# Router logits of the last expert layer from sums over the fifth norm's centred tiles, a turned gather, and the last norm's two sums taken together

**Trace summary.** The page is one execution under the profiler, slowest core; times in us unless marked ns, Lnnn a source line. Parts: engine busy times, 40 slices in busy tenths (PEclk is TensorE's granted clock), DMA queues, the critical chain, the costliest instruction groups (busy, mean ns, idle before and its releaser), DMA issues.

```text
span 2186.9 us, 26285 instructions
## 1 busy us (share of the span) xinstructions
PE 1967.7 (90%) x10356; PEld 1198.2 (55%) x10356; DVE 787.3 (36%) x1327; ACT 536.8 (25%) x927; POOL 239.0 (11%) x177
## 2 busy tenths in 40 slices
PE   8899999999998889999999998888979798888887
PEld 6777897785544467879878443333323242333333
DVE  5556454355343447559845101010111020010103
ACT  6666563231222235211224100000000000000002
POOL 2751520001111120004300000000000000000000
PEclk9899999989999999999998999999999999999999
DMA  6542441087999963222226599999999999999994
GB/s 264 193 193 77 189 146 51 1 306 294 423 422 422 414 264 117 101 78 77 78 80 248 244 412 422 413 421 416 419 419 416 421 413 422 413 422 414 421 416 175
DMA packets 123677, 630.72 MB, mean 288 GB/s; under 512 B 11691, under 2 KB 28459, under 8 KB 68940
## 3 DMA queue, kind: packets, MB, share of 16 engines
q1 hardware_dynamic: 109068, 598.65, 67.8%
q10 hardware_dynamic: 11136, 18.61, 2.3%
q0 software_dynamic: 3392, 12.32, 1.5%
HBM read 608.83 MB, written 20.71 MB: 288 GB/s over the span
## 4 chain that ended last, share of the span: by engine, by line
PE 53%; DMA 29%; ACT 6%; DVE 6%; issue 3%; SPq 2%; POOL 1%; ACTq 0%; DVEq 0%; POOLq 0%
PE psum L867 51%; DMA arena<-in_w 14%; DMA ring<-in_w 9%; DMA ring<-in_moe 4%; PE psum L865 2%; SPq L574 2%; ACT arena L1656 1%; DVE weights_low L2038 1%; ACT weights_high L1615 1%; ACT arena L1597 1%; DVE arena L2046 1%; DMA arena<-in_stream 1%; DVE arena L2038 1%; DMA arena<-y_places,place_of 1%; ACT ring L1656 1%
## 5 line engine op out<-in xcount | busy, mean ns | idle before, releaser
L867 PE MATMUL psum<-ring,arena 128*64 128x512 f32 x3048 | 685.1, 597 | 89.9 <-DMA ring<-in_w 58.4
L867 PEld LDWEIGHTS psum<-ring,arena 128*64 128x64 f32 x3048 | 239.3, 137 | 508.7 <-issue 503.5
L1597 ACT ACTIVATE arena<-psum 128x512 f32<-128x512 f32 (+2 forms) x197 | 107.8, 561 | 1007.8 <-PE psum L867 972.0
L867 PE MATMUL psum<-arena 128*64 128x512 f32 (+6 forms) x1138 | 294.3, 558 | 52.0 <-DMA arena<-in_w 43.8
L867 PE MATMUL psum<-arena_low,weights_high 128*128 128x512 f32 (+1 forms) x704 | 248.7, 372 | 0.0
L867 PEld LDWEIGHTS psum<-arena 128*64 128x64 f32 (+2 forms) x1138 | 126.6, 157 | 217.5 <-issue 202.5
L867 PE MATMUL psum<-features_high_part,weights_high 128*128 128x512 f32 x576 | 228.0, 396 | 14.8 <-DVE weights_low L2038 12.1
L867 PE MATMUL psum<-features_high_part,weights_low 128*128 128x512 f32 x576 | 225.4, 391 | 0.0
L2038 DVE TENSOR_TENSOR arena<-psum,arena 128x512 f32<-128x512 f32 (+2 forms) x48 | 28.9, 602 | 376.2 <-PE psum L867 284.2
L2038 DVE TENSOR_TENSOR weights_low<-ring,weights_high 128x2048 fp32r<-128x2048 f32 (+1 forms) x47 | 110.8, 2362 | 114.1 <-ACT weights_high L1615 110.4
L2046 DVE SCALAR_TENSOR_TENSOR arena<-psum,modp,arena 128x512 f32<-128x512 f32 x64 | 48.0, 751 | 259.6 <-PE psum L867 254.4
(11 more groups left out here) (272 smaller groups left out, 1882.1 us busy)
## 6 DMA issues: line engine op xcount, KB each, us to landing
ring<-in_w SPq DMA_DIRECT2D x288, 1024.0 KB, 23.5
arena<-in_w SPq DMA_DIRECT2D x96, 1024.0 KB, 26.0
ring<-in_moe SPq DMA_DIRECT2D x93, 1024.0 KB, 19.1
ring<-in_stream SPq DMA_DIRECT2D x53, 1024.0 KB, 6.2
arena<-in_stream SPq DMA_DIRECT2D x16, 1024.0 KB, 4.8
in_spectra<-ring ACTq DMA_DIRECT2D x8, 1024.0 KB
ring<-in_spectra SPq DMA_DIRECT2D x8, 1024.0 KB, 5.9
y_places<-arena ACTq DMA_DIRECT2D x15, 512.0 KB, 8.5
```

The costliest lines, as they stand in the source:

```text
L867: ins_ = pe.matmul(o, lhs, rhs, start=start, stop=stop)
L1597: bk.emptied.inc(act.activation(dst, o, func, **more))
```

**Starting point.**

| what | us |
|---|---|
| median of three runs | 2187.93 (2184.05 to 2188.58) |
| the profiled execution's own time | 2188.65 |
| its span | 2186.9 |
| PE busy | 1967.7 (90%) |
| DVE busy | 787.3 (36%) |
| ACT busy | 536.8 (25%) |
| POOL busy | 239.0 (11%) |

**Task.**

```python
x = _ln_affine(ALPHA * x + (1.0 + m_l[2]) * yl, ln_g[i, 0], ln_b[i, 0])     # fifth norm
hl = _modulate(x, m_l[3], m_l[4])                                          # sixth norm: eps 1e-6, then scale and shift
x = _ln_affine(ALPHA * x + (1.0 + m_l[5]) * _expert_choice_moe(hl, ...), ln_g[i, 1], ln_b[i, 1])   # last norm

def _expert_choice_moe(h, w_router, w1, w3, w2):        # 16 experts, each takes its best 64 tokens
    aff = jax.nn.softmax((h @ w_router).astype(F32), -1)
    gate, idx = lax.top_k(jnp.swapaxes(aff, 1, 2), cap)
    xe = h[bidx, idx]
    he = jax.nn.silu(jnp.einsum('becd,edf->becf', xe, w1)) * jnp.einsum('becd,edf->becf', xe, w3)
    ye = jnp.einsum('becf,efd->becd', he, w2) * gate[..., None]
    return jnp.zeros_like(h).at[bidx, idx].add(ye)
```

**Patch.** The sixth norm is no longer carried out tile by tile. Tables of the router's weights, gains and biases (`router_tables`, made before the hyena stage) let TensorE form, from the fifth norm's centred tiles and their squares, the sums from which the sixth norm's mean, its variance and the logits are worked out per token on small arrays. The fifth norm's tiles are multiplied by the root's rows on GpSimd instead of VectorE. The token rows that the gather reads are the fifth norm's output, transposed and normalised on the way out of PSUM. The gather takes them as weights, so that its result comes out turned, and the scale and shift are put on as it leaves PSUM. The arena's first two weight buffers no longer wait, and the other two wait for the fifth norm's output. In the last norm the sums of the tiles and of their squares run side by side, and the variance is the mean square less the squared mean. The counts of fillers change too.

```diff
-                    if name == "w1" and 2 * k + e == WHOLE:
-                        sp.wait_ge(s_lno, 5 * KD)
+                    if name == "w1" and 2 * k + e == WHOLE + 2:
+                        sp.wait_ge(s_lno, 4 * KD)
...
+    pool.wait_ge(s_ea, ROOT_ROWS + 1)
+    for k in range(KD):
+        pool.tensor_tensor(region(2)[:, k, :], region(2)[:, k, :], r_rows, ALU.mult).then_inc(s_lnm, 1)
...
+    o = begin(bk_d)
+    pe.wait_ge(s_abs, CHUNKS + 1)
+    mm(o[:, 0:1], mean_w[:], route[:, 5, 0:1], True, True)
+    mm(o[:, 0:1], mean_w[:], route[:, 5, 0:1], True, True, bk_d)
+    o = begin(bk_d)
+    keep_busy(o, 10)
+    pe.wait_ge(s_abs, CHUNKS + 2)
+    mm(o[:, 0:49], ones[:], route[:, 5, 8:57], True, True, bk_d)
...
-        keep_busy(begin_next(bk_d), 48 if t == 0 else 7)
+        keep_busy(begin_next(bk_d), 36 if t == 0 else 7)
...
-    layer_norm(region(2), region(3), lambda k: pe.wait_ge(s_res, k + 1))
-    layer_norm(x, region(3), lambda k: pe.wait_ge(s_lno, 3 * KD + k + 1),
-               lambda src, ready: token_means(src, ready, 4, 1))
-    router_logits(1, h2, lambda k: pe.wait_ge(s_lno, 4 * KD + k + 1), bk_d)
-    to_tokens(h2)
+    token_means(region(2), lambda k: pe.wait_ge(s_res, k + 1))
+    read(bk_d)
+    along_rows(ln_stat[:, 0, :])
+    keep_busy(begin(bk_a), 4)
+    sums = [begin(bk_d), begin_next(bk_d)]
+    for k in range(KD + 1):
+        if k < KD:
+            pe.wait_ge(s_lnc, KD * ln_no[0] + k + 1)
+            for t in range(ST):
+                mm(sums[0][32 * t:32 * t + 32, 0:P], tab[:, 0, k, :], region(2)[:, k, P * t:P * t + P], k == 0,
+                   k == KD - 1, bk_d if k == KD - 1 and t == ST - 1 else None)
+        if k:
+            pe.wait_ge(s_lnq, KD * ln_no[0] + k)
+            for t in range(ST):
+                mm(sums[1][32 * t:32 * t + 32, 0:P], tab[:, 1, k - 1, :], region(3)[:, k - 1, P * t:P * t + P],
+                   k == 1, k == KD, bk_d if k == KD and t == ST - 1 else None)
+    ln_no[0] += 1
+    o = begin(bk_d)
+    keep_busy(o, 3)
+    read(bk_d)
+    for n in range(2):
+        mm(o[:, P * n:P * n + P], token_sums[n], ident[:], True, True, bk_d if n else None, tr=True)
+    assert bk_a.filled.n == ROOT_ROWS, bk_a.filled.n
     o = begin(bk_a)
-    keep_busy(o, 2)
+    keep_busy(o, 8)
+    pe.wait_ge(s_rstd, HEADS + ln_no[0])
+    for t in range(ST):
+        pick = ident[:, 32 * t:32 * t + 1].broadcast_to([P, P])
+        mm(o[:, P * t:P * t + P], pick, ln_stat[:, 1, :], True, True, bk_a if t == ST - 1 else None)
+    o = begin(bk_d)
+    keep_busy(o, 18)
     pe.wait_ge(s_aff, 1)
     for t in range(ST):
         mm(o[0:NE, P * t:P * t + P], aff[:, t, 0:NE], ident[:], True, True,
-           bk_a if t == ST - 1 else None, tr=True)
-    note["aff_t"] = bk_a.filled.n
+           bk_d if t == ST - 1 else None, tr=True)
+    spare = begin(bk_d)
+    for half in range(2):
+        for t in range(ST):
+            o = begin(bk_a)
+            for n in range(4):
+                k = 4 * half + n
+                if t == 0:
+                    keep_busy(spare, 4 * half)
+                    pe.wait_ge(s_lno, 3 * KD + k + 1)
+                mm(o[:, P * n:P * n + P], x[:, k, P * t:P * t + P], ident[:], True, True,
+                   bk_a if n == 3 else None, tr=True)
+    note["h_rows"] = bk_a.filled.n
     o = begin(bk_d)
-    keep_busy(o, 58)
+    keep_busy(o, 48)
     pe.wait_ge(s_top, 1)
     for t in range(ST):
         mm(o[:, NE * t:NE * t + NE], mask_t[:, P * t:P * t + P], ident[0:NE, 0:NE], True, True,
...
     def gather():
-        for n in range(2):
+        for n in range(KD // 2):
             o = begin(bk_a)
-            for t in range(ST):
-                mm(o, onehot[:, t, :], h_tok[:, t, 512 * n:512 * n + 512], t == 0, t == ST - 1,
-                   bk_a if t == ST - 1 else None)
-        for n in range(2):
-            read(bk_a, 1)
-            o = begin(bk_a)
-            for j in range(4):
-                mm(o[:, P * j:P * j + P], x_sel[:, 0, 512 * n + P * j:512 * n + P * j + P], ident[:],
-                   True, True, bk_a if j == 3 else None, tr=True)
-    keep_busy(begin(bk_a), 5)
+            for j in range(2):
+                k = 2 * n + j
+                for t in range(ST):
+                    last = j == 1 and t == ST - 1
+                    mm(o[:, P * j:P * j + P], h_tok[:, t, P * k:P * k + P], onehot[:, t, :], t == 0,
+                       t == ST - 1, bk_a if last else None)
+    keep_busy(begin(bk_a), 9)
+    pe.wait_ge(s_ea, note["h_rows"])
     pe.wait_ge(s_oh, 1)
     gather()
...
-    layer_norm(x, region(3), summed)
+    note["moe2_end"] = bk_d.filled.n
+    note["stats"] = bk_a.filled.n
+    stats = [begin(bk_a), begin_next(bk_a)]
+    for k in range(KD + 1):
+        for n, (src, done) in enumerate(((x, k), (region(3), k - 1))):
+            if done in (-1, KD):
+                continue
+            if n == 0:
+                summed(done)
+            else:
+                pe.wait_ge(s_lnq, KD * ln_no[0] + done + 1)
+            for t in range(ST):
+                last = done == KD - 1 and t == ST - 1
+                mm(stats[n][32 * t:32 * t + 32, 0:P], mean_w[:, 0:32], src[:, done, P * t:P * t + P],
+                   done == 0, done == KD - 1, bk_a if last else None)
+    ln_no[0] += 1
+    along_rows(ln_stat[:, 0, :], lambda: pe.wait_ge(s_row, 4))
+    along_rows(ln_stat[:, 1, :], lambda: pe.wait_ge(s_rstd, HEADS + ln_no[0] + 2), 9)
...
-    whole(layer_norm(region(2), region(3), lambda k: vcol("ln_g2", k), lambda k: vcol("ln_b2", k), x))
-    whole(layer_norm(region(1), region(3), lambda k: modp[:, 32 + k:33 + k],
-                     lambda k: modc[:, 24 + k:25 + k], h2))
+    for k in range(KD):
+        act.wait_ge(s_lnc, KD * ln_no[0] + k + 1)
+        act.activation(region(3)[:, k, :], region(2)[:, k, :], ACT.Square).then_inc(s_lnq, 1)
+    act.activation(tiny[0:1, 0, 6:7], zero[0:1, :], ACT.Sqrt)
+    rstd(ln_stat[:, 1, :], ln_stat[:, 1, :])
+    rstd(of_token(1), of_token(0))
+    empty(take(), r_rows)
+    rstd(of_token(3), of_token(3))
+    act.activation(tiny[0:1, 0, 6:7], zero[0:1, :], ACT.Exp)
     act.wait_ge(s_r0, 1)
     act.activation(route[:, 0, :], route[:, 0, :], ACT.Exp).then_inc(s_r1, 1)
-    rows_of_tokens(h_tok)
-    o = take()
-    empty(o[0:NE, :], aff_t)
+    for k in range(KD):
+        act.wait_ge(s_lnm, KD * ln_no[0] + k + 1)
+        act.activation(x[:, k, :], region(2)[:, k, :], ACT.Identity, bias=vcol("ln_b2", k),
+                       scale=vcol("ln_g2", k)).then_inc(s_lno, 1)
+    ln_no[0] += 1
+    for half in range(2):
+        for t in range(ST):
+            empty(take(), h_tok[:, t, 512 * half:512 * half + 512], bias=of_token(4)[:, t:t + 1],
+                  scale=of_token(3)[:, t:t + 1])
     def gathered():
-        for n in range(2):
-            empty(take(), x_sel[:, 0, 512 * n:512 * n + 512])
-        for n in range(2):
+        for n in range(KD // 2):
             o = take()
-            empty(o.rearrange("p (k n) -> p k n", k=4), x_sel_t[:, 4 * n:4 * n + 4, :])
+            for j in range(2):
+                k = 2 * n + j
+                ins_ = act.activation(x_sel_t[:, k, :], o[:, P * j:P * j + P], ACT.Identity,
+                                      bias=modc[:, 24 + k:25 + k], scale=modp[:, 32 + k:33 + k])
+            bk.emptied.inc(ins_)
...
+    def router_tables():
+        gain, bias = [vec[:, VAT[name]:VAT[name] + KD] for name in ("ln_g2", "ln_b2")]
+        scale, shift, w = modp[:, 32:40], modc[:, 24:32], router[:, 1]
+        both, own = scratch[:, 0, 384:392], scratch[:, 0, 392:400]
+        parts = [scratch[:, 0, P * n:P * n + P].rearrange("p (k e) -> p k e", k=KD) for n in range(3)]
+        do(dve.memset(tab, 0.0))
+        do(tt(both, gain, scale, ALU.mult))
+        do(tt(parts[1], w, to_logits(scale), ALU.mult))
+        do(tt(parts[2], w, to_logits(shift), ALU.mult))
+        do(tt(own, bias, bias, ALU.mult))
+        after()
+        do(tt(parts[0], parts[1], to_logits(bias), ALU.mult))
+        do(dve.tensor_reduce(fixed[3], own, AX, ALU.add))
+        do(dve.tensor_reduce(fixed[1], parts[1].rearrange("p k e -> p e k"), AX, ALU.add))
+        do(dve.tensor_reduce(fixed[2], parts[2].rearrange("p k e -> p e k"), AX, ALU.add))
+        after()
+        dve.tensor_reduce(fixed[0], parts[0].rearrange("p k e -> p e k"), AX, ALU.add).then_inc(s_abs, 1)
+        do(tt(tab[:, 0, :, 0:NE], w, to_logits(both), ALU.mult))
+        do(ts(tab[:, 0, :, NE], gain, 1.0 / D, ALU.mult))
+        do(dve.memset(tab[:, 1, :, 0], 1.0 / D))
+        after()
+        do(tt(tab[:, 0, :, NE + 1], tab[:, 0, :, NE], bias, ALU.mult))
+        do(tt(tab[:, 1, :, 1], tab[:, 0, :, NE], gain, ALU.mult))
+        done(dve.tensor_copy(route[:, 5, 8:57], take()[:, 0:49]))
+        after_bank()
+        do(ts(fixed[3], fixed[3], 1.0 / D, ALU.mult, MOD_EPS, ALU.add))
...
+    b_at = VAT["ln_b2"]
```

(171 more changed lines are left out.)

**Outcome.** New time over old: 0.9861, so faster.

The changed kernel takes 2156.55 us (median of four runs, 2152.84 to 2156.75); the kernel before took 2185.99 us beside it. The ratio is 0.9861 with a 95% interval of [0.9843, 0.9879]: faster by 1.4%, a change clear of noise and smaller than 2%, where 2157 us had been forecast. The profiled execution spans 2154.8 us.

The account below looks back on a forecast made before the run. The prediction took one serial chain to bound the kernel from hyena projection to first expert product, and transfers to bound the experts. Its sum was 2187.9 - 27 (earlier product) - 4.5 (last norm) + 1 (tables) = 2157 us, range 2146 to 2167.

Parts of the forecast that it names:

- The end follows the first expert product one for one: Experts, bound by transfers with full buffers: bringing the first expert product forward brings the end forward, up to some 39 us.
- Without the sixth norm's rounds and the 512-token logits, the top 64 start at about 1157 us: Router: with new sums and some 25 small VectorE steps of about 0.2 us, the top 64 start there, against 1191.93.
- The fillers hold TensorE's queue beyond the masks: Before the gather: 48 fillers of 0.23 us hold TensorE's queue for 11 us, past the time when the masks stand.
- The gather costs as much as before, while its transposes and their evictions, 2 us, go: Gather ahead of the experts: about the 8.72 us of before, while transposes and evictions worth 2 us go.
- The gather at 1181 us, the first expert product at 1192: Router to experts: gather put at 1181 us, first expert product at about 1192 us, 27 us gained.
- The token rows were to be turned by 1168 us: Before the fillers: TensorE turns the token rows, waiting for GpSimd's eight multiplications and ScalarE, until about 1168 us.
- the 27 of the forecast's sum: Term for the first expert product coming earlier, at about 1192 us: 27 us gained out of 2187.9 us.
- The last norm gains 4.5 us: Last norm: the second round of sums, 5.89 us, leaves the chain, less one extra small step: 4.5 us.
- The tables cost 1 us in the first expert layer: First expert layer: the tables may delay its rows by 1 us.
- The rival: TensorE paces the pairs, and the eight-part gather loses 40 us: Pair loop: gather costs 5 us more in each of eight pairs, 40 lost against 31 gained, 2197 us; slower given 0.03.

**Why the prediction was right.**

The main cause of the measured outcome is that the first expert product comes earlier, and that the eight pairs of experts, paced by transfers, carry its shift to the end one for one. From the copy of the fifth norm's first mean to the first expert product the kernel took 80.20 us before and 52.25 us after: 27.95 us. From that product to the last pair's scatter it took 936.72 and 936.77 us. From the scatter to the end it took 30.34 and 26.50 us: 3.84 us. What brings the product forward is that the masks of the chosen tokens stand 33.8 us sooner after the first mean, now that the sixth norm's rounds, the 512-token logits and the waits for them are gone. No run put these back alone; the trace shows it. The earlier start of the arena's buffers was not tried alone either, but in both kernels all buffers were full and the transfers stood still before the product came. Up to the first mean the traces differ by 0.36 us. Together that is the 32.1 us between the spans of 2186.9 and 2154.8 us; the timed ratio of 0.9861 [0.9843, 0.9879] is worth 30 us.

- *The end follows the first expert product one for one.* Right, and shown in both directions. Fillers are products that nobody reads, 48 of them ahead of the transposes of the masks. With 40 fillers fewer ahead of the masks' transposes the product came 8.07 us earlier and the end 7.81 us (2146.15 us, ratio 0.9824); with 40 more it came 8.91 us later and the end 9.02 us (2163.9 us, ratio 0.9909). In the changed kernel the next transfer is issued 4.50 us after the product, at 1196.03 us, and the last weights arrive at 2123.74, 927.7 us later; before, it was also 927.7 us, from 1224.35 to 2152.01. With eight fillers the transfers stand still only from about 1179 to 1185 us, so a still earlier product could gain some 6 us at most, by an estimate from this trace.

- *Without the sixth norm's rounds and the 512-token logits, the top 64 start at about 1157 us.* Right: 1157.79 us. Counted from the first mean, the masks stand 33.3 us after it instead of 67.1.

- *The fillers hold TensorE's queue beyond the masks.* Right, and it is why only 28 of these 33.8 us arrive. The masks stand at 1172.55 us and are turned at 1180.67; with 8 fillers they were turned 0.06 us after they stood. 33.8 us, less the 8.1 that the fillers take, and the 2.2 us by which the way from the masks' transposes to the first expert product became shorter make the 27.95 (33.8 - 8.1 + 2.2, rounded).

- *The gather costs as much as before, while its transposes and their evictions, 2 us, go.* Right. From the masks' transposes to the first expert product it is 10.86 us against 13.10, and with the earlier gather put back alone the product came 2.30 us later. The products themselves are no cheaper: at a granted clock close to 1.00 the new ones took 7.31 us and the earlier ones, put back, 7.03. The 8.72 us of the kernel before were taken in part at a granted clock of 0.79 (1210 to 1215 us).

- *The gather at 1181 us, the first expert product at 1192.* The product came at 1191.53 us, but this is in part luck: two slips of some 2 us cancel. The gather started at 1183.1 us. The token rows were to be turned by 1168 us, with 11 us of fillers and some 2 us to the gather behind them; the fillers behind the token rows began at 1169.85 us, took 10.9 us, and 2.45 us after their end the gather began. The lateness lies in the token rows. TensorE, waiting for ScalarE and through it for GpSimd, was busy 0.20 us of the 3 us from 1160 to 1163, and from 1165 to 1167 us the granted clock was 0.50; 16 filler records among the transposes took 3.69 us, where eight took 1.06 us at a grant of 1.00 just behind. Against that, the forecast's own terms give 1190 us and not 1192: from the gather to the first expert product the kernel before took 10.93 us, and 2 us were to go. It took 8.4 us. (From 1219.84 to 1192 it is also 28 us and not the 27 of the forecast's sum.) The stretches of the changed kernel in which the clock fell, with span, then PE, PEld, DVE, ACT and POOL busy, granted clock, DMA share, GB/s:

```profile
1157.00:1163.00 6.00, 2.43 (x18) 1.79 (x17) 5.64 (x12) 5.23 (x8) 4.23 (x4) 1.00 1.01 419
1163.00:1170.00 7.00, 7.00 (x50) 7.00 (x50) 6.69 (x15) 3.01 (x5) 0.00 (x0) 0.76 1.01 422
```

- *The last norm gains 4.5 us.* The mechanism was right, the term 0.7 us too large. With the earlier norm put back alone, the stretch from the scatter to the end grew by 3.81 us. What left the chain is more than the second round's 5.89 us (the spread of the means and a squaring went too), and what came into it is more than the one small step that was reckoned with: the squares' sums end 1.3 us later than the means' alone did, the variance needs a square and a subtraction of 0.30 us each on VectorE, and all eight centrings, 4.7 us from 2141.14 us on, stand in the chain, where only one of 0.70 us stood before.

- *The tables cost 1 us in the first expert layer.* Not seen. VectorE begins the first layer's rows 3.44 us later (797.82 against 794.38 us), but in the kernel before it then waited 3.38 us for the last gathered rows, and the mean of the next norm is copied at 826.41 against 826.73 us.

- *The rival: TensorE paces the pairs, and the eight-part gather loses 40 us.* It has fallen: the pairs took 936.77 us against 936.72. The new gather is cheaper for TensorE, by 6.5 us of work and 2.6 us of waiting over the loop's eight gathers, and even that gain does not reach the end: TensorE waits 6.4 us longer for weights instead. With the earlier gather put back alone the pairs took 2.7 us longer, of which 1.70 lie in the first buffers, read at a granted clock of 0.72; had TensorE set the pace, the 2.3 us by which it delayed the first product would have come back in each of seven further pairs, some 16 us in all.

**What to carry to other kernels.**

Where transfers pace a long stage and its buffers stand full ahead of it, the stage's first instruction sets the end: every microsecond of the serial chain in front of it counts in full, and a microsecond of compute inside the stage counts for little (9.1 us of TensorE's work and waiting moved it by 1.0 us at most, the clock of its start apart). This holds only as long as the buffers are full before the stage starts. When such a chain is shortened on one engine, count what stands in the other engines' queues as well: a fixed number of fillers tuned to the old wait turns into the new wait (8.1 us here). A sum of squares taken beside the sum removes a round from a norm at the end of a kernel, but what it is worth has to be read with the extra steps for the variance in it (3.8 us of a round that took 5.9).

**What the runs showed of the hardware that was not expected.**

GpSimd's multiplications, from 1151.31 to 1161.23 us, hold VectorE's small steps for up to as long as one of them lasts. In the changed kernel's timeline a step of four elements takes 0.16 us ahead of them and 1.23 us beside them, while MAX8, the first step of each round of the top 64, with one input from SBUF, keeps its 0.68 us:

```profile
1149.61 0.16 DVE L2141 SCALAR_TENSOR_TENSOR route<-route 128x4 f32<-128x4 f32 x1
...
1151.36 1.23 DVE L2141 SCALAR_TENSOR_TENSOR route<-route 128x4 f32<-128x4 f32 x1 [0.27 <-ACT route L1715]
1152.52 1.42 DVE L2133 TENSOR_TENSOR route<-route 128x64 f32<-128x64 f32 x2
...
1159.29 0.68 DVE L2955 MAX8 top<-arena 16x8 f32<-16x512 f32 x1
```

One multiplication lasts 1.24 us (9.92 us for eight), so the first step ends just as the first multiplication does. The Trainium skill, "SBUF — State Buffer", section "Who interferes with whom", calls the port pair that the two engines share an exclusive lock and states that a VectorE instruction with two inputs in SBUF contends with a GpSimd instruction that reads SBUF, and that one with at most one SBUF input, outside the two-port modes, does not. By that rule, the trace agrees: 1.23 against 0.16 us with two tensors, 0.68 us unchanged with one. It cost the end nothing here, since the fillers held the masks longer; with eight fillers the held step (1.23 us) stands in the chain of waits.

The granted clock fell where TensorE paused for the tables, but not in every execution. From 785 to 790 us it was busy 3.66 of 5 us in the changed kernel and all 5 before; from 790 to 795 us the grant was 0.50, which is the lower level of 1.2 GHz, against 1.00. Ten fillers (20 records) took 4.62 us there, 0.23 us a record, where before 69 records took 7.95 us, 0.12 a record. The four edits of the changed kernel have the same instructions there and the same pause of 1.34 us: the same ten fillers took 4.62 us with the earlier last norm, 3.44 with eight fillers at the masks, and 2.48, at a grant of 1.00, with 88 and with the earlier gather. So the pause alone does not decide it. The inputs of the sums behind these fillers stood at 793.1 us and the sums began at 794.41: fillers at the lower clock can outlast the wait that they are meant to cover, here by 1.3 us. VectorE copied the sums only at 797.38 us, 2.5 us after their last record; the profile puts that wait to an unknown queue, and only one of the four edits shows it as well.

The place of the first mean in the trace varied between 1134.2 and 1141.8 us over the profiled executions of the changed kernel and its four edits, though none of the edits touches what lies ahead of it. Of these 7.6 us, 6.9 stand already at VectorE's copy into filt_rn (782.8 to 789.7 us). Why was not tried; differences of a few microseconds between single spans mean little unless they are counted from such a mark.
